# V comes by one transfer of 2 MB per group of four experts, not by four quarters

## The chip, the cores and the metric

The kernel runs on one core of a Trainium2 chip. The metric is the device time of one execution in microseconds (us), the median of several runs.

## The reference, cut to what matters

Two blocks run one after the other on 512 tokens of width 1024: attention, a gated recurrence and a mixture of 16,384 single-row experts, then pooling, convolution and latent-attention layers. All is float32. The change touches the second half of the expert layer only:

```
u = u_table[experts]
hid = gelu(einsum('nkd,nd->nk', u, xb)) * gates
return einsum('nk,nkd->nd', hid, v_table[experts])
```

Each token picks 8 x 16 experts. The kernel computes the last line for 384 of the 512 tokens as a dense product: the weights of all 16,384 experts (zero where an expert was not picked) times the whole table V, which is 64 MB. The other 128 tokens gather their 128 rows of U and of V each.

## The kernel before, in words

**Dense part.** V is laid out as 32 groups, each of four "experts" r = 0 to 3 of 128 rows: a group is 128 partitions x 4 quarters x 1024 float32, 2 MB, and one quarter is 512 KB. The four quarters of a partition lie next to each other in DRAM (16 KB in a row) and in the buffer. For each quarter TensorE makes 8 (output blocks) x 3 (products of high and low parts) matmuls with 384 columns, which add to all eight PSUM banks over all 32 groups (`spread`, and `spread_last` for group 31, lines 1466 to 1488). After each quarter TensorE raises `p_y` by one.

**What a quarter goes through.** SyncE (SP in the profile) issues the load into `vbuf[g % 2]`; there are two such buffers. ScalarE copies the quarter to `vhi` in the rounded type (line 2103). VectorE writes `vlo = v - vhi` in place, over `vbuf` (line 2920), and raises `p_vs`. TensorE waits for `p_vs` of the quarter and for `p_w`, the weights of the quarter.

**The weights.** For a group two tensors of 768 KB come from DRAM, `gbuf` and `ge` (lines 843 and 844; three buffers each). VectorE multiplies them (line 2906), ScalarE rounds them to `ghi` (line 2109), and VectorE takes the low part `glo` (line 2912).

**Orders that matter.** ScalarE, for each group: four times `vhi`, then four times `ghi`. VectorE, for each group g: four products `ge` of g, two rows of the gathered part, four `glo` of g, four `vlo` of g, then the remaining rows. The rows: GpSimd (POOL) gathers one row per token into a ring of four (U) or six (V) buffers, 512 KB for each gather (lines 933 and 942), and VectorE uses it (lines 2859 and 2869), which lets POOL gather another. Groups 0 to 3 and the time before take what is left of the U rows; groups 5 to 30 take the 128 V rows, about five each.

**SyncE's queue.** In the loop over groups (lines 882 to 892) it waits until group g-3 is multiplied and loads the weights of group g; then for each quarter r it waits until quarter r of group g-2 is multiplied (which frees that quarter of the buffer) and loads quarter r of V of group g. `load_v` also waits that the same quarter of the group before has landed, since all groups share one semaphore per quarter. After group 6 it also loads `hT` back (`kept`, 2 MB). Groups 0 and 1 are loaded earlier, when a buffer is free.

**The end.** `spread_last` waits for all four quarters of group 31. GpSimd's first four weight splits for the next layer (line 920) and ScalarE's `whi` for them stand behind group 31 on their engines.

Of the kernel before, what the change touches and what calls it, by code (L numbers as in the profile page):

```python
# [34 lines left out]
D = 1024  # L35
# [35 lines left out]
TAIL = KEYS - AHEAD * TT - PER_STAGE * (TD // STAGE)  # L71
# [260 lines left out]
def build(nc, a):  # L332

    with ExitStack() as ctx:
# [8 lines left out]
        def region(name, *shape, dtype=F32):  # L343

            size = int(np.prod(shape))
            if size >= T and size % 64 == 0:
                top[0] = (top[0] + 63) // 64 * 64
            place[name] = top[0]
            top[0] += (size + 7) // 8 * 8
            assert top[0] <= COLUMNS, (name, top[0])  # L350
            return nc.alloc_sbuf_tensor_at(name, [P, *shape], dtype, offset=base + 4 * place[name])[:]
# [9 lines left out]
        def sem(name):  # L361
            return ctx.enter_context(nc.semaphore(name))
# [118 lines left out]
        vbuf = [region("v0", 4, D)]  # L481
# [79 lines left out]
        def raw_parts(name, *columns):  # L561

            parts = [nc.alloc_sbuf_tensor_at(f"raw_{name}{i}", [P, n, T], F32R, offset=base + 4 * column)[:]
                     for i, (column, n) in enumerate(columns)]

            def raw(k):
                out = []
                for half in range(2):
                    x, n = half * KD + k, 0
                    for part, (_, size) in zip(parts, columns):  # L570
                        if n <= x < n + size:
                            out.append(part[:, x - n, :])
                        n += size
                return out
            return raw
# [114 lines left out]
        p_v = [sem(f"v_loaded{r}") for r in range(4)]  # L690
# [8 lines left out]
        p_y = sem("expert_group_multiplied")  # L699
# [56 lines left out]
        def _(sp):  # L756
# [62 lines left out]
            def next_u(u, i=None):  # L819

                s = U_AT + RING + u
                if u < KEYS - RING:
                    sp.wait_ge(done, at(FREED[s - RING], i, 4))
                    piece = a["u"][s - U_AT] if i is None else a["u"][bass.ds(i * 4 + (s - U_AT), 1)].rearrange("o p n -> (o p) n")
                    sp.dma_start(slot[s % RING], piece.rearrange("p (k m) -> p k m", k=8)).then_inc(loaded[s % RING], 16)
# [6 lines left out]
            def write_gates(t, c, signal):  # L832
                sp.dma_start(a["gates"][4 * c:4 * c + 4, :, t].rearrange("g i n -> i g n"),
                             stage[t % 2][:, 4 * c:4 * c + 4].rearrange("p g r t -> p g (r t)")).then_inc(signal, 16)

            def load_v(g, r):
                if g:
                    sp.wait_ge(p_v[r], 16 * g)
                sp.dma_start(vbuf[g % 2][:, r, :], a["v"][g][:, r * D:(r + 1) * D]).then_inc(p_v[r], 16)

            def load_gates(g):
                b = g % 3
                sp.dma_start(gbuf[b].rearrange("p t r n -> p t (r n)"), a["gates"][g]).then_inc(p_g[b], 16)
                sp.dma_start(ge[b], a["early"][4 * g - KEPT:4 * g - KEPT + 4].rearrange("r p t -> p r t")).then_inc(p_g[b], 16)

            last = TD // STAGE - 1
            for t in range(TD // STAGE):
                for r in range(PER_STAGE):
                    next_u(AHEAD * TT + PER_STAGE * t + r)
                    if t and r < PIECES:  # L850
                        if r == 0:
                            sp.wait_ge(p_st, STAGE // 4 * t)
                        write_gates(t - 1, r, p_gw[(t - 1) % 2])
                if t == 0:
                    sp.wait_ge(p_tc, 1 + GT)
                    for r in range(4):
                        load_v(0, r)
            sp.wait_ge(p_gw[0], (last + 1) // 2 * PIECES * 16)
            sp.wait_ge(p_gw[1], last // 2 * PIECES * 16)
            for n in range(TAIL):  # L860
                next_u(KEYS - TAIL + n)
                if n == 0:
                    sp.wait_ge(p_st, STAGE // 4 * (last + 1))
                    sp.dma_start(gbuf[0][:, last].rearrange("p r n -> p (r n)"),
                                 stage[last % 2][:, 0].rearrange("p r t -> p (r t)")).then_inc(p_g[0], 16)
                    sp.dma_start(gbuf[0][:, 0:last], a["gates"][0, :, 0:last].rearrange("i t (r n) -> i t r n", r=4)).then_inc(p_g[0], 16)
                    sp.dma_start(a["gates"][2:4, :, last].rearrange("g i n -> i g n"),
                                 stage[last % 2][:, 2:4].rearrange("p g r t -> p g (r t)")).then_inc(p_gw[1], 16)
                if n == 2:
                    for b in range(4):  # L870
                        sp.wait_ge(p_hw[b], (KEYS - KEPT) // 4 * 16)
                    sp.dma_start(gbuf[1][:, last].rearrange("p r n -> p (r n)"),
                                 stage[last % 2][:, 1].rearrange("p r t -> p (r t)")).then_inc(p_g[1], 16)
                    sp.dma_start(gbuf[1][:, 0:last], a["gates"][1, :, 0:last].rearrange("i t (r n) -> i t r n", r=4)).then_inc(p_g[1], 16)
                for c in range(2 * n - 1, min(2 * n + 1, PIECES)):
                    if c > 0:
                        write_gates(last, c, p_gw[1])
                if n >= TAIL - 2:
                    load_v(1, 2 * (n - TAIL + 2))
                    load_v(1, 2 * (n - TAIL + 2) + 1)  # L880
            sp.wait_ge(p_gw[1], (last // 2 + 1) * PIECES * 16)
            for g in range(2, GROUPS):
                if g > 2:
                    sp.wait_ge(p_y, 4 * (g - 2))
                load_gates(g)
                for r in range(4):
                    sp.wait_ge(p_y, 4 * (g - 2) + r + 1)
                    load_v(g, r)
                if g == len(U_ROWS_AT) + 2:
                    sp.wait_ge(r_use, SLOTS)  # L890
                    sp.wait_ge(r_kept, 16)
                    sp.dma_start(hT, a["kept"]).then_inc(r_kept, 16)
# [827 lines left out]
        def _(act):  # L1720
# [225 lines left out]
            for n in range(HEADS * TT):  # L1946
# [25 lines left out]
                if n in FILLED:  # L1972
                    name, r = FILLED[n]
# [124 lines left out]

            def v_high(g):
                b = g % 2  # L2100
                for r in range(4):
                    act.wait_ge(p_v[r], 16 * (g + 1))
                    act.activation(vhi[b][:, r, :], vbuf[b][:, r, :], ACT.Copy).then_inc(p_vh, 1)  # L2103

            def weight_high(g):
# [8 lines left out]
            for u in range(KEYS - TAIL, KEYS):  # L2114
                if u == KEYS - 1:
                    weight_high(0)
                ahead_gelu(u)
                if u == KEYS - TAIL:
                    v_high(0)
            act.wait_ge(p_gw[1], TD // STAGE // 2 * PIECES * 16)  # L2120
            for g in range(1, GROUPS):
                v_high(g)
                weight_high(g)
                if g == len(U_ROWS_AT):
                    act.wait_ge(r_use, SLOTS)
                    act.activation(row_w, row_hid, ACT.Gelu).then_inc(p_gx, 1)
# [127 lines left out]
            for s in range(STEPS):  # L2254
                n, tiles = s % TT, HEAD_TILES_AT[s]
# [1089 lines left out]
```

## Time and profile before

| what | value |
|---|---|
| median of 3 runs | 3132.17 us (3131.17 to 3133.61) |
| the profiled execution | 3126.84 us, span 3125.0 us |
| TensorE busy | 3070.7 us, 98% |
| VectorE busy | 2066.3 us, 66% |
| ScalarE busy | 1166.5 us, 37% |
| DMA moved | 538.95 MB, mean 172 GB/s over the span |
| V transfers | 128 of 512 KB, median 7.8 us from issue to landing |
| stage of the V groups | from about 1066 to 1610 us of the span |

Busy shares are taken over the whole span; the stage that the change touches is about a sixth of it and has another balance, so it has to be read by stretches. A transfer's "landing" counts from its issue, and holds whatever is ahead of it in its queue.

### The profile page before, as it was taken

Reading aid. Unit: us, or ns where it says so; the run is one execution under the profiler, and the core shown is the slowest. Engines: PE = TensorE matmul, PEld = TensorE weight load, DVE = VectorE, ACT = ScalarE, POOL = GpSimd, SP = SyncE. Lnnn points to the kernel's source line nnn. Section 1 sums busy time; section 2 is a strip of 40 time slices with the busy share of each in tenths; the row PEclk is TensorE's granted clock in tenths of the full one; section 3 lists DMA queues with packets and bytes.
Section 4 is the critical chain, followed back from the end, with each engine's and each line's share of the span. In section 5 each row is a group of like instructions: output and inputs, shape, how many; then the busy total and the mean of one; then the engine's idle time right before and its main releaser. Section 6 shows DMA issues by size and latency. Waiting matters only on the chain.

```text
span 3125.0 us, 44199 instructions
## 1 busy us (share of the span) xinstructions
PE 3070.7 (98%) x16765; PEld 2714.1 (87%) x16765; DVE 2066.3 (66%) x3441; ACT 1166.5 (37%) x1668; POOL 777.3 (25%) x431
## 2 busy tenths in 40 slices
PE   8999999999999899999999999999999999999998
PEld 7788899999999899999998888888887877788887
DVE  6685559998998688888867664544444354346663
ACT  4444334345555433333333223332324344423322
POOL 2302436533333334444420002000003421140000
PEclk9999999999999999999999999999999999999999
DMA  5201346579999999999923323333323311133322
GB/s 166 85 28 53 92 137 198 161 229 356 344 352 346 360 352 392 376 381 373 380 89 94 100 90 97 97 94 100 95 88 97 94 48 41 48 95 93 96 88 95
DMA packets 185741, 538.95 MB, mean 172 GB/s; under 512 B 17536, under 2 KB 75136, under 8 KB 184960
## 3 DMA queue, kind: packets, MB, share of 16 engines
q1 hardware_dynamic: 130496, 376.58, 36.5%
q0 software_dynamic: 36864, 134.23, 11.4%
q10 hardware_dynamic: 18240, 26.26, 2.4%
q8 instruction: 88, 1.44, 0.2%
q14 instruction: 53, 0.43, 0.0%
HBM read 481.92 MB, written 52.69 MB: 171 GB/s over the span
## 4 chain that ended last, share of the span: by engine, by line
PE 87%; DVE 9%; DMA 2%; ACT 1%; issue 1%; SPq 0%; POOL 0%; DVEq 0%; ACTq 0%
PE ring_banks L301 23%; PE ring_banks L303 23%; PE ring_banks L302 22%; PE work_banks L301 3%; PE work_banks L303 3%; PE work_banks L302 3%; PE work_banks L1450 2%; PE ring_banks L1612 1%; PE work_banks L1581 1%; DMA slot<-u 1%; PE work_banks L1584 1%; PE ring_banks L1286 1%; DVE hot L2835 1%; DVE vlo L2920 1%; PE work_banks L1599 1%
## 5 line engine op out<-in xcount | busy, mean ns | idle before, releaser
L301 PE MATMUL ring_banks<-xx,wlo 128*128 128x512 f32 (+2 forms) x2704 | 1000.6, 370 | 9.0 <-DVE wlo L2309 6.7
L303 PE MATMUL ring_banks<-xx,whi 128*128 128x512 f32 (+2 forms) x2704 | 992.1, 367 | 0.0
L302 PE MATMUL ring_banks<-xx,whi 128*128 128x512 f32 (+2 forms) x2256 | 820.9, 364 | 0.0
L1724 ACT ACTIVATE whi<-slot 128x1024 fp32r<-128x1024 f32 x427 | 451.5, 1059 | 899.0 <-DMA slot<-w 572.8
L920 POOL TENSOR_TENSOR wlo<-slot,whi 128x1024 fp32r<-128x1024 f32 x167 | 414.6, 2489 | 1379.8 <-ACT whi L1724 1379.4
L301 PEld LDWEIGHTS ring_banks<-xx,wlo 128*128 128x128 f32 x2704 | 509.9, 189 | 73.0 <-DVE wlo L2309 6.6
L303 PEld LDWEIGHTS ring_banks<-xx,whi 128*128 128x128 f32 x2704 | 509.8, 189 | 63.5
L302 PEld LDWEIGHTS ring_banks<-xx,whi 128*128 128x128 f32 x2256 | 425.8, 189 | 47.1 <-issue 0.2
L2309 DVE TENSOR_TENSOR wlo<-slot,whi 128x1024 fp32r<-128x1024 f32 x260 | 317.3, 1223 | 184.5 <-ACT whi L1724 174.4
L942 POOL DMA_INDIRECT v_row<-v,row_numbers x128 | 190.5, 1488 | 252.6 <-DVE row_sum L2869 205.1
L2103 ACT ACTIVATE vhi<-v 128x1024 fp32r<-128x1024 f32 x128 | 135.0, 1061 | 314.7 <-DMA v<-v 314.0
L933 POOL DMA_INDIRECT u_row<-u_rows,row_numbers x128 | 165.1, 1290 | 316.5 <-DVE u_row L2859 296.5
L301 PE MATMUL ring_banks<-ghi,vlo 128*128 128x384 f32 x512 | 173.1, 338 | 7.8 <-DVE vlo L2920 6.6
L302 PE MATMUL ring_banks<-glo,vhi 128*128 128x384 f32 x512 | 172.2, 336 | 0.0
L303 PE MATMUL ring_banks<-ghi,vhi 128*128 128x384 f32 x512 | 172.2, 336 | 0.0
L301 PE MATMUL work_banks<-ghi,vlo 128*128 128x384 f32 x512 | 171.4, 335 | 0.0
L303 PE MATMUL work_banks<-ghi,vhi 128*128 128x384 f32 x512 | 171.1, 334 | 0.0
L302 PE MATMUL work_banks<-glo,vhi 128*128 128x384 f32 x512 | 171.1, 334 | 0.0
L2859 DVE SCALAR_TENSOR_TENSOR u_row<-u_row,token_rows 128x1024 f32<-128x1024 f32 x128 | 151.6, 1219 | 11.2 <-DMA u_row<-u_rows,row_numbers 11.2
L2869 DVE SCALAR_TENSOR_TENSOR row_sum<-v_row,row_weights,row_sum 128x1024 f32<-128x1024 f32 x126 | 154.8, 1277 | 0.0
L2920 DVE TENSOR_TENSOR vlo<-v,vhi 128x1024 fp32r<-128x1024 f32 x128 | 154.5, 1269 | 0.0
L2517 DVE TENSOR_TENSOR hT<-hT,ring_banks 128x512 f32<-128x512 f32 x32 | 22.0, 686 | 134.4 <-PE ring_banks L303 134.3
(513 smaller groups left out, 4955.1 us busy)
## 6 DMA issues: line engine op xcount, KB each, us to landing
slot<-w SPq DMA_DIRECT2D x301, 512.0 KB, 3.6
slot<-u SPq DMA_DIRECT2D x128, 512.0 KB, 4.9
v<-v SPq DMA_DIRECT2D x128, 512.0 KB, 7.8
gates<-stage SPq DMA_DIRECT2D x47, 512.0 KB, 9.1
early<-early ACTq DMA_DIRECT2D x120, 192.0 KB, 5.4
gbuf<-gates SPq DMA_DIRECT2D x30, 768.0 KB, 8.0
ge<-early SPq DMA_DIRECT2D x30, 768.0 KB, 13.7
hT<-xT SPq DMA_DIRECT2D x8, 256.0 KB, 6.7
```

What stands on the lines that cost most here:

```text
L301: pe.matmul(out, w[1], x[0], start=start, stop=False)
L302: pe.matmul(out, w[0], x[1], start=False, stop=False)
L303: return pe.matmul(out, w[0], x[0], start=False, stop=stop)
L920: pool.tensor_tensor(w_lo, slot[s % RING], w_hi.bitcast(F32), ALU.subtract).then_inc(split, 1)
L933: pool.indirect_dma_start(u_row[s % U_RING], None, a["u_rows"], bass.IndirectOffsetOnAxis(ap=row_at[:, s:s + 1], axis=0)).then_inc(r_l[s % ...
L942: pool.indirect_dma_start(v_row[s % V_RING], None, a["v"].rearrange("g p (r d) -> (g p r) d", r=4), bass.IndirectOffsetOnAxis(ap=row_at[:, ...
L1724: act.activation(whi[s % RING], slot[s % RING], ACT.Copy).then_inc(whr, 1)
L2103: act.activation(vhi[b][:, r, :], vbuf[b][:, r, :], ACT.Copy).then_inc(p_vh, 1)
L2309: dve.tensor_tensor(w_lo, slot[s % RING], w_hi.bitcast(F32), ALU.subtract).then_inc(split_v_, 1)
L2859: dve.scalar_tensor_tensor(row, row, 1.0, xt, ALU.mult, ALU.mult, accum_out=row_hid[:, s:s + 1]).then_inc(r_use, 1)
L2869: dve.scalar_tensor_tensor(total, row, row_w[:, s:s + 1], total, ALU.mult, ALU.add).then_inc(r_use, 1)
L2920: dve.tensor_tensor(vlo[b][:, r, :], vbuf[b][:, r, :], vhi[b][:, r, :].bitcast(F32), ALU.subtract).then_inc(p_vs, 1)
```

## The change

The load of a group's V is one transfer of 2 MB. It waits for the fourth quarter of group g-2, so for the whole buffer, where each quarter waited for its own. Two semaphores, one per buffer, replace four, one per quarter; the wait for the landing of the group before goes. ScalarE waits once per group. Group 0's four loads and group 1's four also become one each.

```
-            def load_v(g, r):
-                if g:
-                    sp.wait_ge(p_v[r], 16 * g)
-                sp.dma_start(vbuf[g % 2][:, r, :], a["v"][g][:, r * D:(r + 1) * D]).then_inc(p_v[r], 16)
+            def load_v(g):
+                sp.dma_start(vbuf[g % 2].rearrange("p r d -> p (r d)"), a["v"][g]).then_inc(p_v[g % 2], 16)
...
-                    for r in range(4):
-                        load_v(0, r)
+                    load_v(0)
...
-                if n >= TAIL - 2:
-                    load_v(1, 2 * (n - TAIL + 2))
-                    load_v(1, 2 * (n - TAIL + 2) + 1)
+                if n == TAIL - 2:
+                    load_v(1)
...
                 load_gates(g)
-                for r in range(4):
-                    sp.wait_ge(p_y, 4 * (g - 2) + r + 1)
-                    load_v(g, r)
+                sp.wait_ge(p_y, 4 * (g - 2) + 4)
+                load_v(g)
...
             def v_high(g):
                 b = g % 2
+                act.wait_ge(p_v[b], 16 * (g // 2 + 1))
                 for r in range(4):
-                    act.wait_ge(p_v[r], 16 * (g + 1))
                     act.activation(vhi[b][:, r, :], vbuf[b][:, r, :], ACT.Copy).then_inc(p_vh, 1)
```

## Rows read from the trace of the kernel before

**Rows 1.** Stretches of one stage: length, busy time per engine, TensorE's clock, DMA share, GB/s.

```profile
1302.00:1336.00 34.00, 34.00 (x198) 34.00 (x197) 26.90 (x33) 11.78 (x16) 14.64 (x10) 1.00 0.99 378
1088.00:1092.00 4.00, 4.00 (x17) 4.00 (x17) 4.00 (x6) 1.06 (x1) 0.00 (x0) 0.66 1.00 401
1592.00:1596.00 4.00, 3.99 (x15) 3.48 (x14) 3.33 (x3) 0.09 (x1) 1.41 (x1) 0.57 0.00 0
```

**Rows 2.** SyncE's issues in order of time: start, length from first to last, times.

```profile
1310.31 12.81 SPq L839 DMA_DIRECT2D v<-v  x4
1323.17 0.42 SPq L843 DMA_DIRECT2D gbuf<-gates  x1
1323.64 0.43 SPq L844 DMA_DIRECT2D ge<-early  x1
1326.95 12.81 SPq L839 DMA_DIRECT2D v<-v  x4
```

**Rows 3.** ScalarE in order of time, same stretch, and one undisturbed run of four.

```profile
1065.56 3.89 ACT L2103 ACTIVATE vhi<-v 128x1024 fp32r<-128x1024 f32 x4
...
1322.75 1.06 ACT L2103 ACTIVATE vhi<-v 128x1024 fp32r<-128x1024 f32 x1 [7.69 <-DMA v<-v]
...
1330.66 1.06 ACT L2103 ACTIVATE vhi<-v 128x1024 fp32r<-128x1024 f32 x1 [4.32 <-DMA v<-v]
1331.63 1.75 ACT L2109 ACTIVATE ghi<-ge 128x384 fp32r<-128x384 f32 x4
```

**Rows 4.** VectorE in order of time, same stretch.

```profile
1332.17 1.97 DVE L2912 TENSOR_TENSOR glo<-ge,ghi 128x384 fp32r<-128x384 f32 x4 [3.96 <-ACT ghi L2109]
1334.05 4.62 DVE L2920 TENSOR_TENSOR vlo<-v,vhi 128x1024 fp32r<-128x1024 f32 x4
1338.59 3.67 DVE L2869 SCALAR_TENSOR_TENSOR row_sum<-v_row,row_weights,row_sum 128x1024 f32<-128x1024 f32 x3
```

**Rows 5.** Issues near 1156 us: KB each, us from issue to landing.

```profile
hT<-kept SPq DMA_DIRECT2D x1, 2048.0 KB, 9.8
v<-v SPq DMA_DIRECT2D x1, 512.0 KB, 4.5
```

**Rows 6.** The same at 1322.50 and 1339.2 us, a group's fourth quarter each.

```profile
v<-v SPq DMA_DIRECT2D x1, 512.0 KB, 7.8
...
v<-v SPq DMA_DIRECT2D x1, 512.0 KB, 5.6
```

**Rows 7.** Queues at 1162 to 1164 us: packets, MB, share of 16 engines.

```profile
q1 hardware_dynamic: 39, 0.64, 75.0%
q0 software_dynamic: 37, 0.15, 18.8%
```

**Rows 8.** Queues at 1338 to 1340 us.

```profile
DMA packets 242, 0.85 MB, mean 423 GB/s; under 512 B 30, under 2 KB 39, under 8 KB 242
```

**Rows 9.** The chain that ended last, at the stage's end: start, us, what.

```profile
1572.39 4.17 DMA v<-v
1576.58 1.06 ACT vhi L2103
1577.64 0.42 ACT ghi L2109
1578.09 1.97 DVE glo L2912 x4
1580.05 11.13 DVE vlo L2920 x4
1591.32 0.41 PE ring_banks L301
```

**Rows 10.** TensorE's waits at 1066 to 1125 us, then at 1570 to 1612 us.

```profile
PE ring_banks L301 <- DVE vlo L2920: 4.2, 1, 4.2
...
PE ring_banks L301 <- DVE vlo L2920: 2.3, 1, 2.3
```

**Rows 11.** The chain that ended last, at the stage's start.

```profile
1071.97 6.78 DMA u_row<-u_rows,row_numbers
...
1087.34 0.66 PE ring_banks L301
```

**Rows 12.** Queues at 1072 to 1074 us.

```profile
q0 software_dynamic: 115, 0.41, 59.1%
q1 hardware_dynamic: 62, 0.25, 33.7%
```

**Rows 13.** The issue of `ge` at 1157.33 us, behind the load of hT.

```profile
ge<-early SPq DMA_DIRECT2D x1, 768.0 KB, 17.7
```

## The prediction

> **What bounds the kernel now.** I read the stretches first, then each engine's order of time over one group, then the queues of the DMA.
>
> In the middle of the V stage TensorE is busy for 34.00 of 34.00 us at the full granted clock, so nothing but TensorE sets the pace there; at the same time the DMA engines are busy for 0.99 of it and move 378 GB/s [rows 1]. The pace of a group is the distance between the same issue of two groups: 1326.95 - 1310.31 = 16.64 us [rows 2]. In that time go 2048 KB of V, 1536 KB of weights and five gathered rows of 512 KB, 6.29 MB together, which over 16.64 us is the 378 GB/s of the row. So there are two things to watch: whether V still comes in time, and whether the DMA, which has some 10% to spare against the 423 GB/s that it reaches [rows 8], keeps up when the issues come in one burst.
>
> TensorE waits at two places of the stage: 4.2 us before group 1 and 2.3 us before group 31 [rows 10]. Both waits stand on the path that sets the end, since TensorE is the bound before and after.
>
> **How much time V has, before.** Call E the moment when TensorE has finished group g-2. Quarter 0 of group g is issued 12.5 us before E, and quarter 3 at E: the four issues span 12.81 us and the last one takes 0.33, so it begins at 1322.79 [rows 2]. TensorE wants quarter 0 of group g at E + 16.64. Behind the landing of quarter 3 stand, in order: vhi of it (1330.66), ghi (1331.63), glo (1332.17), vlo (1334.05), and the first vlo done 1.15 later at 1335.2, with 4.2 us to spare until 1339.4 [rows 3, 4].
>
> **Middle of the stage, after.** The 2 MB are issued at E. From their landing on, the four vhi can't be spread any more: they take 3.89 in a row, so the last starts 2.83 after the first [rows 3]; from there the chain above is 4.55. Together 7.4 us. V must therefore land within 16.64 - 7.4 = 9.2 us, say 9.1 with the hand-offs. The glo of every quarter, though it needs no V, is behind V's landing: ghi stands behind the four vhi on ScalarE, glo and vlo behind ghi on VectorE.
>
> How long does a 2 MB load take there? No V load of this size is in the trace, but the load of hT has the same 128 x 16 KB: 9.8 us from its issue, 0.4 us behind a quarter that landed after 4.5 us [rows 5]. So 2 MB took 9.8 + 0.4 - 4.5 = 5.7 us behind the quarter. A whole V is a first quarter and three quarters of that, 4.5 + 0.75 x 5.7 = 8.8 us. From above: the fourth quarters elsewhere landed after 5.6 and 7.8 us, which with 4.3 gives up to 12.1 [rows 6]; from below: 4.17 for a quarter with no gathers beside it [rows 9] and 3 x 1.24 at 423 GB/s [rows 8], 7.9. I take 8.8, because two things that lengthened 5.6 and 7.8 go: the two V quarters that were still ahead in the queue at E, and the gathers just behind E. VectorE uses its last rows 11 us or more after V lands, so the gathers that this releases move by some 4 us away from V's start.
>
> A second row speaks for it. While hT was loading against gathered rows, queue 1 had 39 packets with 0.64 MB and queue 0 had 37 with 0.15 MB [rows 7]: equal numbers of packets, four times the bytes. In quarters of 4 KB per partition V has no such advantage; in 16 KB it has. This is what the Trainium skill says under "DMA: Bandwidth & Descriptors", section "Queues, rings and completion order": each DMA engine goes round the queues by packets. The trace agrees (39 against 37); by equal bytes instead, the three quarters behind the first would take 1.57 MB at half of 423 GB/s, 7.4 us, and V would be late by 2.8.
>
> With 8.8 against 9.1, an average group is just in time, and the scatter of 2.2 us between fourth quarters [rows 6] makes some late. A late group gives the next one slack: the next V was issued one group earlier, and has landed meanwhile. So lateness x costs x/2 per group. I take half of the 24 groups, each 0.8 us late and every second of these hidden: about 12 x 0.4 = 5 us. Bounds: 0, and 13 x (12.1 - 9.1) = 39.
>
> The clock can add to it. After the two waits of rows 10 the granted clock fell to 0.66 and 0.57 over 4 us [rows 1], the 1.2 GHz level for part of the stretch, which costs 1.4 and 1.7 us. Stalls under a microsecond I take as free of it; at 3 us each it would be 13 x 1.7 = 22 more.
>
> **The DMA's burst.** V and the next weights, 3.67 MB, are issued within a microsecond of E, then nothing until the next E. At 410 GB/s the 6.29 MB need 15.3 us. The weights come behind V and are wanted by VectorE only some 23 us after E: 8.8 for V, 4.4 to glo, then glo, vlo and three rows [rows 4]. I take nothing for it in the middle. At one place it isn't hidden: group 6's V, hT and the weights of group 7 are issued together, 5.8 MB. Before, ge landed after 17.7 us, at 1175.0 [rows 13]; now 1.5 MB more of V are ahead of it, 3.7 us. V of group 7 starts behind that, at 1178.7, lands some 5 us later at about 1184, plus 7.4 is 1191.4, where TensorE wants it at 1189.1. I take 2 us (0 to 5).
>
> **Start.** Group 1 was late by 4.2 us because VectorE waited for U rows: the chain goes through a gather that took 6.78 us, to TensorE's start at 1087.34 [rows 11]. Two quarters of V of group 2 were moved at the same time, 0.25 MB in two of these microseconds [rows 12], about 0.5 MB in all; without them the rows come 1.3 us sooner. I take -1.3 (0 to -5.9, which is the whole wait and its clock). V of group 2, issued at 1083, lands long before VectorE's glo of that group. The loads of groups 0 and 1 have 10 us or more to spare and cost nothing either way, and so do the removed waits and issues on SyncE, which nothing waits for.
>
> **End.** Group 31 needs all four quarters, and has no slack [rows 9]. Before, its last quarter landed 4.17 us after E and one vhi stood behind it. Now three quarters more come, 3 x 1.24 = 3.7 us, +0.2 for the slower start of a queue, and 2.83 us for the three vhi that had been done: +6.8. Nothing hides it: glo, the 11.13 us of vlo and TensorE move as a block, and GpSimd's splits, which slow vlo down from 4.62 [rows 4] to 11.13, stand behind the same ScalarE work, so they move with it. Bounds: 6.5 (V at 423 GB/s) and 10.8 (a landing after 12.1), and 0 if GpSimd's splits no longer met vlo, which their order behind ScalarE's ghi excludes; the idle time there grows from 2.3 to 9.1, its half clock was paid before too.
>
> **Sum.** 5 + 2 - 1.3 + 6.8 = +12.5 us. On the profiled execution: 3126.84 + 12.5 = 3139.3. The median is 5.3 above that execution, so for the median 3132.17 + 12.5 = 3144.7, taken as 3145.
>
> **Rivals.**
> *Full rate (0.17).* V is moved at the 423 GB/s of rows 8 as soon as it starts, and lands within 7.9 us: no group of the middle is late, 16.64 - 7.4 - 7.9 leaves 1.3. For it: the packets of rows 7. Against it: 5.7 us for 2 MB [rows 5] is 368 GB/s. Then 0 + 0 - 1.3 + 6.6 = +5.3, 3137.5: within 0.2%.
> The Trainium skill gives, in "DMA: Bandwidth & Descriptors", section "Anatomy of one DMA", 2.0 us plus bytes over 436e3; that would be an estimate of 6.8 us, which is this rival. The 9.8 us of hT doesn't bear it out.
> *Late V (0.20).* The first part of V waits behind gathers and leftover weights as the fourth quarters did, and it lands after 10.5 to 12.1 us. For it: 7.8 [rows 6], and weights left in queue 1 at E. Against it: the gathers move away. Price: 13 x 2.2 = 29 at 11.3 us, and half-clock stretches after 7 of the 13 stalls, 12; with the rest, 2 - 1.3 + 6.8, it is +48: 3180.
> *The start gives it back (0.08), not slower.* The U rows of the first groups are free of V, VectorE isn't held before group 1, and TensorE doesn't idle: -4.2 and -1.7 for the clock. It decides if the gather lands by about 1074.6, after 2.6 instead of 6.78 us. Then with a middle at 0: -5.9 + 0 + 6.8 = about +1, 3133. For it: the wait is there and is the longest; against it: the rows themselves fill queue 0.
> *My forecast: 0.55.*
>
> **Range and chances.** What can be told from no change is 0.2%, 6.3 us. Slower: nearly all of my case (0.53) and of the late V: 0.73. Same: the full rate, most of the start, and the rest of mine: 0.24. Faster: 0.03, a part of the start's rival with a middle that gains nothing more. The range reaches from the start of the full-rate case, 3135, to just over the late V at 3184; outside are the start's rival and a V later than 12 us with its clock.
>
> **What would show it.** One V transfer per group, landing 8 to 10 us after issue; ScalarE's vhi as x4 with one wait for the DMA; TensorE's waits for vlo or glo in the middle as a few of under 1 us; the wait before group 31 near 9 us; TensorE's next work after the stage later by as much as the sum. Wrong if the landing has a median over 10.5 (waits of 2 us at every second group) or under 8, or if the end's wait is under 7 us.

## The result and the profile after

| | before | after |
|---|---|---|
| median | 3132.13 us (19 runs) | 3142.46 us (19 runs) |
| profiled execution | 3126.84 us, span 3125.0 | 3144.04 us, span 3142.2 |

The medians are 10.3 us apart. The ratio of the runs is 1.0035, 95% interval 1.0028 to 1.0041: slower by 11.0 us (8.8 to 12.8). Forecast were 3145 and +12.5 us.

The two profiled executions differ by 17.2 us, more than the medians, so first one has to see which part isn't the change. The first changed instruction is V's load of group 0. It is issued at 714.38 us before and at 719.48 us after: 5.1 us are there already. Part of them is a stretch at the half clock that only one of the executions had, long before anything changed. The stretch 275 to 305 us of before and then of after (length, busy time per engine, clock, DMA share, GB/s):

```profile
275.00:305.00 30.00, 30.00 (x194) 27.03 (x193) 18.90 (x35) 2.05 (x4) 0.00 (x0) 1.00 0.06 19
```

```profile
275.00:305.00 30.00, 30.00 (x185) 27.23 (x185) 17.03 (x31) 2.01 (x4) 0.00 (x0) 0.89 0.00 1
```

So I compare by stage: from E(0), the end of group 0 (read from the issue that waits for it), to the first transpose in group 31's work. E(g) is the end of group g in what follows. That is 1594.54 - 1083.12 = 511.4 us before and 1612.73 - 1088.49 = 524.2 after, +12.8 us. From the first changed instruction to E(0) both need 369 us.

The middle of the stage in the changed kernel, an undisturbed stretch and one with a wait, which answer to the first of [rows 1], and the end:

```profile
1313.00:1347.00 34.00, 34.00 (x198) 34.00 (x197) 28.91 (x36) 11.12 (x16) 14.62 (x10) 1.00 0.97 377
1460.00:1494.00 34.00, 32.66 (x189) 32.37 (x188) 29.08 (x35) 11.60 (x19) 13.76 (x10) 1.00 0.97 373
1609.00:1617.00 8.00, 7.79 (x38) 7.76 (x39) 6.97 (x8) 1.26 (x2) 2.28 (x1) 0.80 0.02 4
```

TensorE is still full in most of the stage; the 16.64 us from group to group stand. V's transfers on the page, to set beside 7.8 us for a quarter: 32 of them, with a median of 8.2 us for four times the bytes (8.2 too for groups 2 to 31, 8.1 for groups 8 to 30).

```profile
v<-v SPq DMA_DIRECT2D x32, 2048.0 KB, 8.2
```

What SyncE issues for groups 24 and 25, against [rows 2]: V and the next weights within 1.5 us, and then nothing for 15.

```profile
1464.04 0.33 SPq L837 DMA_DIRECT2D v<-v  x1
1464.42 0.43 SPq L841 DMA_DIRECT2D gbuf<-gates  x1
1464.89 0.60 SPq L842 DMA_DIRECT2D ge<-early  x1
1480.69 0.33 SPq L837 DMA_DIRECT2D v<-v  x1
```

The chain that ended last, for group 7, for group 24 and for group 31 (start, us, what), beside [rows 9]:

```profile
1177.61 11.49 DMA v<-v
1189.12 3.90 ACT vhi L2098 x4
1193.03 0.42 ACT ghi L2104
1193.47 1.28 DVE glo L2907 x3
...
1195.44 1.15 DVE vlo L2915
1196.72 0.41 PE ring_banks L301
...
1464.04 10.33 DMA v<-v
1474.40 3.90 ACT vhi L2098 x4
...
1481.99 0.41 PE ring_banks L301
...
1583.98 7.72 DMA v<-v
1591.72 3.90 ACT vhi L2098 x4
1595.63 0.42 ACT ghi L2104
1596.07 1.97 DVE glo L2907 x4
1598.04 11.04 DVE vlo L2915 x4
1609.21 0.66 PE ring_banks L301
```

Each reads the same way: landing, four vhi in a row, ghi, glo, vlo, TensorE. Group 24 took 10.3 us to land and TensorE started 17.95 us after the issue, where a group takes 16.64. The 30 transfers of groups 2 to 31 landed after 7.6 to 11.8 us.

TensorE's waits for vlo between 1060 and 1640 us, against 6.6 us in two waits before [rows 10]. (Two waits for other things stand ahead of E(0), outside the stage that is compared.)

```profile
PE ring_banks L301 <- DVE vlo L2915: 19.2, 9, 8.3
```

By group: 2.24 before group 1, 1.76 before 2, 1.16 before 3, 2.50 before 7, then 0.54, 1.34, 0.53 and 0.83 before 18, 24, 26 and 28, and 8.28 before 31.

### The profile page after: what moved, and what is told of

Read it like the earlier page. It is cut to its first block, busy times and chain, and to the rows that moved or that the text cites. A ratio compares the mean times of both kernels' runs of the same rounds, so it can differ in the third digit from the quotient of the medians.

```text
span 3142.2 us, 43983 instructions
## 1 busy us (share of the span) xinstructions
PE 3074.9 (98%) x16765; PEld 2715.6 (86%) x16765; DVE 2066.8 (66%) x3441; ACT 1156.7 (37%) x1668; POOL 774.5 (25%) x431
## 3 DMA queue, kind: packets, MB, share of 16 engines
q0 software_dynamic: 36864, 134.23, 11.4%
## 4 chain that ended last, share of the span: by engine, by line
PE 82%; DVE 10%; DMA 4%; ACT 2%; issue 1%; SPq 0%; POOL 0%; DVEq 0%; ACTq 0%
PE ring_banks L301 22%; PE ring_banks L303 22%; PE ring_banks L302 22%; PE work_banks L301 2%; PE work_banks L303 2%; PE work_banks L302 2%; PE work_banks L1445 2%; DMA v<-v 2%; PE ring_banks L1607 1%; PE work_banks L1576 1%; DMA slot<-u 1%; DVE vlo L2915 1%; DMA u_row<-u_rows,row_numbers 1%; ACT vhi L2098 1%; PE work_banks L1579 1%
## 5 line engine op out<-in xcount | busy, mean ns | idle before, releaser
L1719 ACT ACTIVATE whi<-slot 128x1024 fp32r<-128x1024 f32 x427 | 451.6, 1060 | 901.1 <-DMA slot<-w 574.7
L2098 ACT ACTIVATE vhi<-v 128x1024 fp32r<-128x1024 f32 x128 | 125.0, 1048 | 344.9 <-DMA v<-v 344.9
L2854 DVE SCALAR_TENSOR_TENSOR u_row<-u_row,token_rows 128x1024 f32<-128x1024 f32 x128 | 151.8, 1221 | 11.1 <-DMA u_row<-u_rows,row_numbers 11.1
L301 PEld LDWEIGHTS ring_banks<-ghi,vlo 128*128 128x128 f32 x512 | 96.6, 189 | 23.2 <-issue 23.1
## 6 DMA issues: line engine op xcount, KB each, us to landing
gbuf<-gates SPq DMA_DIRECT2D x30, 768.0 KB, 10.3
```

The source lines that it names most:

```text
L301: pe.matmul(out, w[1], x[0], start=start, stop=False)
L1719: act.activation(whi[s % RING], slot[s % RING], ACT.Copy).then_inc(whr, 1)
L2854: dve.scalar_tensor_tensor(row, row, 1.0, xt, ALU.mult, ALU.mult, accum_out=row_hid[:, s:s + 1]).then_inc(r_use, 1)
```

## The experiments

The stage length is counted as above; a "wait" is TensorE's wait for vlo. The time is a median of 6 to 19 runs. The stage and the waits come from one profiled execution of each kernel, and the same code can differ from one to the next: TensorE waited 1.8 us before group 2 in the changed kernel and not at all in the kernel with hT last, which issues the same work up to group 6.

| kernel | median, us | ratio to before | stage, us |
|---|---|---|---|
| before | 3132 | | 511.4 |
| changed | 3142.46 | 1.0035 (1.0028 to 1.0041) | 524.2 |
| quarters, issued late | 3141.41 | 1.0033 (1.0020 to 1.0045) | 520.2 |
| changed, hT last | 3139.38 | 1.0027 (1.0018 to 1.0036) | 520.6 |
| changed, group 31 by quarters | 3133.77 | 1.0005 (0.9996 to 1.0014) | 514.5 |
| before, group 2 late | 3128.31 | 0.9988 (0.9979 to 0.9997) | 510.6 |
| before, weights first | 3127.25 | 0.9988 (0.9979 to 0.9997) | 508.0 |
| changed, weights first | 3125.62 | 0.9979 (0.9970 to 0.9988) | 505.0 |
| before, both | 3124.51 | 0.9977 (0.9966 to 0.9987) | 504.9 |

The median of before was 3131.19 beside "quarters, issued late", "hT last" and "changed, weights first", and 3131.89 beside the other four. The ratio column can differ a little from the ratio of the medians shown.

### The late issue without the size

```
-                for r in range(4):
-                    sp.wait_ge(p_y, 4 * (g - 2) + r + 1)
-                    load_v(g, r)
+                sp.wait_ge(p_y, 4 * (g - 2) + 4)
+                for r in range(4):
+                    load_v(g, r)
```

> The kernel before, but all four quarters of a group from 2 on are issued when the whole buffer is free: the late issue of the change without its size. Theory A (queues take turns by packets, so 16 KB packets protect V from the gathered rows and 4 KB ones don't): the fourth quarter lands 10 to 12 us after the first is issued, not about 8.2 as the 2 MB transfer does, but the U rows of groups 2 and 3 come sooner, so TensorE's waits before groups 2 and 3 (1.8 and 1.2 us after the change) shrink below 0.5. The four vhi are spread again, so in the middle few waits; before group 31 a wait of 2.3 + 3.9 = 6.2 us. Time 3132 + 4 to + 8 = 3136 to 3140. Theory B (size does not matter, only the late issue): the fourth quarter lands after 8.2 us, the waits of groups 2 and 3 stay at 1.8 and 1.2; time about the same.

ScalarE's start of the four vhi of one group in this kernel, whose loads were issued from 1249.71 us on:

```profile
1254.81 1.06 ACT L2103 ACTIVATE vhi<-v 128x1024 fp32r<-128x1024 f32 x1 [9.76 <-DMA v<-v]
1256.70 1.06 ACT L2103 ACTIVATE vhi<-v 128x1024 fp32r<-128x1024 f32 x1 [0.83 <-DMA v<-v]
1257.95 1.06 ACT L2103 ACTIVATE vhi<-v 128x1024 fp32r<-128x1024 f32 x1 [0.18 <-DMA v<-v]
1260.83 1.06 ACT L2103 ACTIVATE vhi<-v 128x1024 fp32r<-128x1024 f32 x1 [1.82 <-DMA v<-v]
```

The fourth starts 11.1 us after the first issue; over the 30 groups the median is 9.7 us (8.2 to 15.3), against 8.2 for the landing of the one transfer. So four small transfers cost V some 1.5 us of landing, not the 2 to 4 of theory A. And about half of that comes without any turn taken with gathered rows. The queues in a stretch of 2 us while V lands, 3 to 6 us after its first issue, in this kernel and then in the changed one:

```profile
DMA packets 199, 0.73 MB, mean 367 GB/s; under 512 B 20, under 2 KB 20, under 8 KB 199
q1 hardware_dynamic: 199, 0.73, 98.1%
```

```profile
DMA packets 51, 0.84 MB, mean 418 GB/s; under 512 B 0, under 2 KB 0, under 8 KB 0
q1 hardware_dynamic: 51, 0.84, 100.4%
```

No gathered row moves there (there is no line of queue 0), and so it is between 3 and 5 us after the first issue in all groups from 9 to 30 of both kernels, but for 2 packets in one. With the DMA just as busy, the 4 KB packets move a median of 369 GB/s over these groups and the 16 KB packets 426, which makes 0.8 us for 2 MB. The rest of the 1.5 us isn't settled; the fourth quarter is issued some 1.5 us behind the first, and rows come in again before V has landed. The waits before groups 2 and 3, the other mark of theory A, are 0 and 0.7 us here; but that before group 2 is also gone in the other kernels with the 2 MB transfer, so it says nothing about size.

The early vhi give the later landing back: three of four are done when the last quarter lands, and no group from 8 to 30 waits. The waits are 2.7 and 0.7 us before groups 1 and 3, 3.4 before group 7, and 6.3 before group 31, where 6.2 was worked out. The time missed the expectation on the slow side (3136 to 3140; its interval reaches from 3137.5 to 3145.3): the wait before group 7, 5.2 us with the clock, had been left out of it. The time isn't apart from the changed kernel's. So most of the loss is the late issue's, not the size's; in the sum of the change the size loses the spread of the vhi and wins in the transfer, and about cancels.

### Group 31 alone by quarters

```
+                if g == GROUPS - 1:
+                    for r in range(4):
+                        sp.wait_ge(p_y, 4 * (g - 2) + r + 1)
+                        sp.dma_start(vbuf[g % 2][:, r, :], a["v"][g][:, r * D:(r + 1) * D]).then_inc(s_x[r], 16)
+                    continue
...
+                    if g == GROUPS - 1:
+                        act.wait_ge(s_x[r], 32)
```

(`s_x` are semaphores of an earlier load, which stand at 16 by then. ScalarE's one wait for the whole transfer is left out for this group.)

> The changed kernel, but group 31 alone is loaded by four quarters, each when its quarter of the buffer is free. Theory A (the end costs what was worked out: 3.7 us of transfer and 2.8 us of vhi in a row): TensorE's wait before group 31 goes from 8.3 back to 2.3 us, the time falls by 6 us, to about 3136. Theory B (the wait is held by the slow vlo beside GpSimd's splits in any case): it stays above 6 us and the time at 3142.

TensorE's waits for vlo from 1570 to 1640 us, which is the one before group 30; then VectorE's vlo of group 31 and GpSimd's splits, of this kernel:

```profile
PE ring_banks L301 <- DVE vlo L2923: 1.2, 1, 1.2
```

```profile
1594.70 4.64 DVE L2923 TENSOR_TENSOR vlo<-v,vhi 128x1024 fp32r<-128x1024 f32 x4
```

```profile
1594.50 15.92 POOL L920 TENSOR_TENSOR wlo<-slot,whi 128x1024 fp32r<-128x1024 f32 x4 [18.89 <-ACT whi L1724]
```

The wait before group 31 is gone altogether, not just back at 2.3, and that is partly another effect: here vlo took 4.64 us for four and not 11, beside GpSimd's splits, of which the first took 8.2 us in place of 3.1. In this kernel the splits began 0.2 us ahead of vlo; in the kernels with a slow vlo they began 0.4 to 1.1 us behind it. Whether that decides which engine loses is not shown. TensorE wanted group 31 at 1584.19 + 16.64 = 1600.8 us. With vlo at its usual 11.1 us it would have been ready at 1605.8, so an estimate of the wait is 5.0 us. Before, the wait was 2.3 us; here the last quarter landed 6.9 us after its issue, not 4.2, and VectorE began vlo 1.4 us later behind it, held up by the rows of group 30.

The time is 8.7 us below the changed kernel's and not apart from before. Neither theory is shown by it: of the 8.3 us of wait, some 5 went with the fast vlo. What shows theory A's terms is the chain of the changed kernel above, 7.72 against 4.17 us of transfer and three vhi more in the row, and the kernel with quarters issued late, where the late issue alone took the wait from 2.3 to 6.3 us. Middle and start, still changed here, left 3.1 us in the stage.

### The weights first

```
             for g in range(1, GROUPS):
-                v_high(g)
                 weight_high(g)
+                v_high(g)
```

> The changed kernel, but on ScalarE the four ghi of a group stand ahead of its four vhi. Theory A (V is late because 7.4 us of work stand behind its landing, most of it the weights'): only one vhi and one vlo, 2.3 us, are left behind the landing; TensorE's waits before groups 7, 18, 24, 26 and 28 go (the landings stay at 8 to 11.5 us), and before group 31 the wait goes to 0 to 2 us, since vlo is done before GpSimd's splits begin. Those before groups 2 and 3, which hang on U rows, stay. In all 4.2 + 2.5 + 6 to 8 us and the half clock of the last: time 3142 - 14 = 3128 or less. Theory B (the burst of 3.67 MB makes the DMA the bound): the waits in the middle stay, 5 us or more, and the time is above 3134.

ScalarE, VectorE and GpSimd for group 31 in this kernel; its V is issued at 1571.44 us:

```profile
1574.10 1.93 ACT L2104 ACTIVATE ghi<-ge 128x384 fp32r<-128x384 f32 x4 [5.91 <-DVE ge L2901]
1579.32 3.91 ACT L2098 ACTIVATE vhi<-v 128x1024 fp32r<-128x1024 f32 x4 [3.28 <-DMA v<-v]
```

```profile
1575.39 1.96 DVE L2907 TENSOR_TENSOR glo<-ge,ghi 128x384 fp32r<-128x384 f32 x4
1580.41 4.63 DVE L2915 TENSOR_TENSOR vlo<-v,vhi 128x1024 fp32r<-128x1024 f32 x4 [3.06 <-ACT vhi L2098]
```

```profile
1584.25 11.29 POOL L915 TENSOR_TENSOR wlo<-slot,whi 128x1024 fp32r<-128x1024 f32 x4 [25.32 <-ACT whi L1719]
```

ghi and glo are done before V lands at 1579.3; vlo begins 1.1 us behind the first vhi, and all four are done at 1585.0, before TensorE wants them at 1588.1. There is no wait from group 4 on. V even lands later here (median 8.7 us over the groups, up to 12.6 for group 7, where the changed kernel had 8.2 and 11.5), and it costs nothing. So theory B falls: with the same burst and the same bytes the DMA keeps up. The 7.4 us behind the landing were the reason why V was late. At the end the exchange does one thing more: vlo takes 4.63 us for four, against 11.04 in the changed kernel, since GpSimd's splits begin only with its last piece. So a part of the 8.3 us of wait that go there is the splits'. The kernel is 17 us faster than the changed kernel and, by the ratio, 6.6 us (3.8 to 9.4) faster than before.

### hT loaded last

```
-                if g == len(U_ROWS_AT) + 2:
+                if g == GROUPS - 1:
```

> The changed kernel, but the load of hT stands behind V of group 31, not behind V of group 6. Theory A (the 2 MB of hT delayed the weights and V of group 7): V of group 7 lands 8 to 9.5 us after its issue instead of 11.5, and the wait of 2.5 us before group 7 is under 0.5; all else stays; time 3142 - 2.5 = 3139.5. Theory B (group 7 is late for another reason, for instance the first V rows): the wait stays at 2 to 3 us and the time at 3142.

V of group 7 in this kernel, KB and us from issue to landing:

```profile
v<-v SPq DMA_DIRECT2D x1, 2048.0 KB, 9.8
```

It was 11.5 us, and the wait before group 7 went from 2.50 to 0.81 us. Both are short of what theory A gave (9.5 and 0.5) but far from theory B's. What holds the rest isn't shown; group 7 also follows the first full burst of gathered V rows. The median is 3.1 us below the changed kernel's, in line with 2.5, but the two intervals overlap, and the wait before group 2 went as well (1.8 us), which this edit can't have touched. The evidence is the landing and the wait, not the time.

### Before, with group 2 issued late

```
-                    sp.wait_ge(p_y, 4 * (g - 2) + r + 1)
+                    sp.wait_ge(p_y, 4 if g == 2 else 4 * (g - 2) + r + 1)
```

> The kernel before, but the four quarters of group 2 alone are issued when its whole buffer is free. Theory A (V quarters beside the U rows held up group 1; the late issue moved them away): the time from the end of group 0 to that of group 1 falls from 22.7 us to 19 to 21, the wait before group 1 from 4.2 to 2.2 to 2.8, as in the three kernels with the late issue; all later waits as before; time 3132 - 2 = 3130. Theory B (those 2 us are chance, as where the half clock falls): the wait stays at 4.2 and the time at 3132.

TensorE's waits in the stage, against 6.6, 2, 4.2 before, and the gather of U rows in the chain that ended last, where before had 6.78 us [rows 11]; then that gather in the changed kernel:

```profile
PE ring_banks L301 <- DVE vlo L2920: 5.8, 3, 2.9
```

```profile
1071.23 5.45 DMA u_row<-u_rows,row_numbers
```

```profile
1075.62 5.26 DMA u_row<-u_rows,row_numbers
```

TensorE's wait before group 1 is 2.9 us and the distance from E(0) to E(1) 21.4 us (before: 22.7), both just outside theory A's 2.2 to 2.8 and 19 to 21. The seven kernels with a late group 2, the changed one among them, show 19.1 to 21.4 us, waits of 2.2 to 3.2 and a gather of 5.2 to 5.7; the two without, 22.7 and 23.5, 4.2 and 4.1, and 6.8 and 6.7. The direction is shown by all; the size, 1 to 2 us of wait, is what the runs agree on, and the rest depends on where a stretch of half clock falls. The median is 3.6 us below before (by the ratio 0.9 to 6.6), more than the stage's 0.8.

### Before, with the weights first

The same exchange of two lines as above, in the kernel before.

> The kernel before, with four quarters, but on ScalarE the four ghi of a group ahead of its four vhi. Theory A (behind the last quarter's landing stood the weights' work; with it gone, group 31 is in time): the wait of 2.3 us before group 31 and the half clock behind it go, the rest stays, 3132 - 4 = 3128. With the weights first the size of the transfer is then worth little: the changed kernel with the same order (3125.6) is 2 us faster by its start. Theory B (the gain of the weights first needs the one transfer, for instance since the quarters' landings now hold up ghi of the next group): no gain here, 3132.

No wait before group 31 and none at all after group 1; 3127.25, by the ratio 3.8 us below before (0.9 to 6.6). Theory A holds. Here too the last vlo ended, at 1580.7, before GpSimd's splits began at 1580.8, so the 2.3 us hold both the weights' work and the slow vlo. The run also says how little of the changed kernel's gain with this order is the transfer's.

### Before, with both

> The kernel before with both: group 2's quarters issued late, and ghi ahead of vhi. If the two gains are separate, as both theories A have it, they add: wait before group 1 about 2.5, none before group 31, time 3132 - 2 - 4 = 3126. If either is chance, 3128 to 3130.

TensorE waits 2.35 us before group 1 and 0.4 before groups 2 and 3, and never after. 3124.51, 7.2 us (4.1 to 10.6) below before, where the two gains alone make 3.6 + 3.8 = 7.4: they add. It is the fastest of these kernels, but not apart from the changed kernel with the weights first.

## Why the prediction was right

**The end (6.8 us).** From E(29) to TensorE's first matmul of group 31 it is 18.9 us before and 25.2 after, 6.3 more, of which 6.0 (8.28 - 2.31) show as wait. The transfer took 7.72 in place of 4.17, 3.5 where 3.9 was worked out, and three vhi 2.8. The 0.2 us for a slower start of the queue in those 3.9 had no row behind it, and no run shows it. The block behind it moved as a whole (vlo 11.04 against 11.13). It is the change's largest term in the chain of one execution.

**The middle (5 us).** Four waits, 3.2 us in all; the four groups are 4.2 us longer from end to end. The threshold of 9.1 us is borne out closely: V landed after 9.5, 10.3, 9.5 and 9.8 us before the four waits, and waits of 0.5, 1.3, 0.5 and 0.8 follow, each the landing less 9.0. Landings of 9.1 and less had none, nor had group 8 at 9.3, which followed the late group 7. The 8.8 us for V was too long: the median over groups 8 to 30 is 8.1, nearer to the 7.9 of the full-rate rival, so fewer groups were late than the half I took, and each by as much as assumed. Which groups are late the runs don't tell. In the first 7 us behind V's issue 78 packets of rows moved at group 24, which landed after 10.3 us, and 89 at group 25, which landed after 8.6. The fit of the Trainium skill, "DMA: Bandwidth & Descriptors", section "Anatomy of one DMA", by which the prediction estimated 6.8 us, is given there for transfers issued by GpSimd; V is issued by SyncE, and no group landed in under 7.6.

**Group 7 (2 us).** 2.50 us; V landed 11.5 us after its issue, where 11.4 was worked out (1184 less E, 1172.6). With hT moved 1.7 of them are gone.

**The start (-1.3 us).** The gather ahead of group 1 got 1.5 us shorter (6.78 to 5.26), where 1.3 was worked out. The wait fell by 2.0, and E(0) to E(1) by 3.6 us, since no stretch at the half clock followed it this time. But my term and the rival in which the start gives it back both stopped there: groups 2 and 3 then waited 1.8 and 1.2 us, and their periods were 2.0 and 1.2 us longer than before. I had looked at V's landing there and not at the U rows, whose gathers ran beside the burst for 9.56 and 8.95 us. In the chain that ended last:

```profile
1095.38 9.56 DMA u_row<-u_rows,row_numbers
...
1114.02 8.95 DMA u_row<-u_rows,row_numbers
```

The wait before group 2 came back in no other kernel with the 2 MB transfer, that before group 3 in all of them at 0.3 to 1.4 us, and with late quarters too (0.7; 0.4 with group 2 alone late). So the first is open, and the second goes with the late issue. In all the start is -0.4 us where I had -1.3: group 1 gave back more than was worked out, by the chance of the clock, and the cost behind it had been left out.

**The clock.** No stretch at the half clock came in the middle, where the waits are at most 1.3 us; behind the 8.28 us wait it was 0.80 over 8 us, 1.6 us lost, as behind the 2.3 us before [rows 1]. The length of a wait alone doesn't tell it: behind 2.50 us before group 7 it stayed at 1.00 in the changed kernel and was 0.79 over 8 us with group 31 by quarters.

**The DMA's burst** was rightly taken as harmless in the middle, as the weights first show. But the turn by packets [rows 7], which was to favour V, had little to act on there: as seen above, hardly a row moves beside V from 3 to 5 us behind its issue, so that part of V's landing owes nothing to turns, and the larger packets moved faster by themselves. Where two queues do meet, the weights pay: at 1178 to 1180 us of the changed kernel, where weights of 1.5 KB per packet compete with rows, and at 1182 to 1184, where V runs alone (packets, MB, share of 16 engines):

```profile
q0 software_dynamic: 158, 0.58, 71.0%
q1 hardware_dynamic: 159, 0.24, 32.3%
```

```profile
DMA packets 65, 0.87 MB, mean 434 GB/s; under 512 B 3, under 2 KB 13, under 8 KB 13
```

Equal numbers of packets again, this time with less than half of the bytes for queue 1.

The sum of the terms was 12.5; the stage grew by 12.8 and the median by 10.3. From end to end of the groups the stage's 12.8 are -0.4 (start), +2.4 (group 7), +4.2 (middle) and +6.6 (end, to the first transpose), where -1.3, 2, 5 and 6.8 were worked out. Each has the right sign, and for the middle, group 7 and the end the chains show the mechanism that was worked out. That the stage's sum is met to 0.3 us is luck: the errors of the terms nearly cancel, and a single wait differs by more than that between executions.

## What to carry to other kernels

When loads are joined and wait for the whole buffer, count two things: the time from the last free to the first use, less the work that stands behind the landing, and at the last group the pieces that had been done one by one and now stand in a row. Before the load is made faster, look at what stands behind its landing without needing it: here an exchange of two lines on ScalarE made the late load free, and let VectorE's last work end before GpSimd's could slow it. And where two profiles differ by more than the medians, find the first changed instruction and see what differs ahead of it.

## What the runs showed of the hardware

- Where two queues both have work, they share the DMA by packets: 39 with 0.64 MB against 37 with 0.15 MB [rows 7], and 159 with 0.24 MB against 158 with 0.58 MB above. This is the rule of the Trainium skill, "DMA: Bandwidth & Descriptors", section "Queues, rings and completion order". The trace agrees in the counts; what the page calls a packet is a bundle of some 9 to 17 descriptors, while the trace's packets here are single pieces of 1.5 to 16 KB.
- The size of the packets counts without any rival too: with V alone on the DMA and the DMA busy throughout, 16 KB packets moved 418 GB/s and 4 KB packets 367 in the two stretches shown. The same 2 MB landed after 8.2 us as one transfer of 16 KB packets, and after 9.7 us as four transfers of 4 KB packets.
- 2 MB with no gathers beside it landed after 7.7 us, where [rows 9] had 4.17 for 512 KB.
- VectorE's subtraction of two 128x1024 operands takes 1.15 us; beside GpSimd's it took 2.8 on average (four in 11.04 us: the first at full speed, then 3.4 each, while GpSimd's took 3.3; alone GpSimd's take 2.4). Once, beside the same work, it took 1.16 (four in 4.64) while GpSimd's first took 8.2 us. Which of the two engines loses was not settled.
